# Making the weights of the last four tiles one tile later, and splitting the last store 320 to 192

## What was changed

`weigh` of tile 60 moves from behind dot 60 to behind dot 61, and so on to `weigh` of tile 62, which now stands behind dot 63; that of tile 63 is last. TensorE's and ScalarE's orders in the loop are unchanged. Of the last scaling and store VectorE and the first queue take 320 columns instead of 256, ScalarE and its queue 192.

```diff
+OUT_SP = 2 * P + 64
...
-        sp.dma_start(out[:, 0:2 * P], x1[:, 0:2 * P]).then_inc(out_done, 16)
+        sp.dma_start(out[:, 0:OUT_SP], x1[:, 0:OUT_SP]).then_inc(out_done, 16)
...
-        act.activation(x1[:, 2 * P:], xg[:, 2 * P:], ACT.Copy, scale=rstf).then_inc(fin_act, 1)
+        act.activation(x1[:, OUT_SP:], xg[:, OUT_SP:], ACT.Copy, scale=rstf).then_inc(fin_act, 1)
...
-        act.dma_start(out[:, 2 * P:], x1[:, 2 * P:]).then_inc(out_act_done, 16)
+        act.dma_start(out[:, OUT_SP:], x1[:, OUT_SP:]).then_inc(out_act_done, 16)
...
-            weigh(k)
+            if k < len(BATCHES) - SINGLES:
+                weigh(k)
+            elif k > len(BATCHES) - SINGLES:
+                weigh(k - 1)
...
+        weigh(len(BATCHES) - 1)
         dve.wait_ge(rw_done, 2)
...
-        dve.tensor_scalar(x1[:, 0:2 * P], xg[:, 0:2 * P], rstf, None, ALU.mult).then_inc(fin_done, 1)
+        dve.tensor_scalar(x1[:, 0:OUT_SP], xg[:, 0:OUT_SP], rstf, None, ALU.mult).then_inc(fin_done, 1)
```

## What the kernel has to compute

```python
# t tokens, 8 heads, 16 experts each: 128 experts a token, out of 16384
u = u_tab[eb]                                                  # gathered rows of 1024 float32
a = gelu(einsum('td,tkd->tk', hb, u), approximate=False) * gb  # one dot product an expert
x = x + einsum('tk,tkd->td', a, v_tab[eb])                     # rows v, weighted by a
out = x * rsqrt(mean(x * x, axis=-1) + 1e-6) * g_final
```

## Where the time went without the edit

| what | value |
|---|---|
| time of the kernel, median of 3 runs | 334.18 us (333.29 to 334.25) |
| profiled execution, slowest core (core 2) | 335.8 us |
| cores of that execution | 332.0 to 335.8 us |
| busy: TensorE, VectorE, ScalarE, GpSimd | 79%, 55%, 17%, 22% |
| chain that ended last: gathered rows, all DMA | 34%, 38% |
| last scaling, 256 columns each: VectorE, ScalarE | 0.35 us, 0.51 us |
| last stores issued, core 2: after VectorE's part, after ScalarE's | at 333.25 us, at 333.41 us |

### One profiled run, no edit

One profiled execution on the slowest core, in us unless ns is written; L12 is line 12 of the kernel. 1 busy time (PEld: TensorE's weight loads), 2 busy tenths in 40 slices (PEclk: granted clock), 3 DMA queues, 4 the chain that ended last, 5 costly groups with the idle time before them and its releaser, 6 DMA issues.

```text
span 335.8 us, 4612 instructions; the slowest of 8 cores (332.0 to 335.8 us)
## 1 busy us (share of the span) xinstructions
PE 265.4 (79%) x1604; PEld 128.3 (38%) x1604; DVE 184.1 (55%) x708; ACT 56.7 (17%) x114; POOL 75.5 (22%) x98
## 2 busy tenths in 40 slices
PE   8899999999999888857595797577786668658663
PEld 6898744688345534312232132111321112212110
DVE  2205499991411285788556874688444344444363
ACT  3242004024500331230004000030000000000003
POOL 2000036000030045132322233422422423233300
PEclk9879999999999988599979787977858977798599
DMA  6999999999999989999999999999999999999981
GB/s 171 277 343 329 333 341 332 330 339 332 333 329 338 327 280 322 331 333 338 335 332 339 327 335 336 346 321 332 339 331 325 347 335 334 344 338 340 317 288 39
DMA packets 16066, 106.89 MB, mean 318 GB/s; under 512 B 1798, under 2 KB 2310, under 8 KB 3756
## 3 DMA queue, kind: packets, MB, share of 16 engines
q0 software_dynamic: 9504, 67.11, 59.5%
q1 hardware_dynamic: 6252, 39.10, 35.4%
q10 hardware_dynamic: 288, 0.39, 0.3%
HBM read 106.33 MB, written 0.26 MB: 317 GB/s over the span
## 4 chain that ended last, share of the span: by engine, by line
PE 43%; DMA 38%; DVE 12%; issue 3%; ACT 2%; POOL 1%; SPq 0%; DVEq 0%; ACTq 0%
DMA rows<-table,idx 34%; PE psum L422 10%; PE psum L635 6%; DVE rows L1173 6%; PE psum L410 5%; PE psum L518 4%; PE psum L492 4%; DMA wslot<-weights 4%; PE psum L437 3%; PE psum L626 2%; PE psum L543 1%; PE psum L507 1%; PE psum L616 1%; DVE picked L1121 1%; POOL rows L844 1%
## 5 line engine op out<-in xcount | busy, mean ns | idle before, releaser
L1173 DVE SCALAR_TENSOR_TENSOR rows<-rows,psum 128x1024 f32<-128x1024 f32 x64 | 78.2, 1221 | 63.1 <-DMA rows<-table,idx 51.1
L626 PE MATMUL psum<-hsplit,sel 64*128 64x512 f32 x256 | 51.2, 487 | 54.1 <-DVEq L872 51.8
L844 POOL DMA_INDIRECT rows<-table,idx x62 | 58.8, 949 | 150.4 <-PE psum L635 118.4
L635 PE MATMUL psum<-rows,wide_w 128*32 128x512 f32 x512 | 82.1, 769 | 1.4 <-DVE wide_w L1186 0.7
L626 PEld LDWEIGHTS psum<-hsplit,sel 64*128 64x128 f32 x256 | 21.8, 207 | 98.1 <-DVEq L872 85.0
L786 ACT ACTIVATE ge<-dots 128x2 f32<-128x2 f32 (+1 forms) x34 | 6.9, 203 | 157.5 <-DVE rows L1173 153.3
L635 PEld LDWEIGHTS psum<-rows,wide_w 128*32 128x32 f32 x512 | 15.6, 128 | 44.0 <-issue 29.7
L942 DVE SCALAR_TENSOR_TENSOR cacc<-cpad,prm,cacc 128x64 f32<-128x64 f32 x120 | 30.2, 329 | 0.1
L410 PE MATMUL psum<-xT,wslot 128*128 128x96 f32 (+1 forms) x160 | 21.6, 303 | 1.1 <-DMA wslot<-weights 1.1
L410 PEld LDWEIGHTS psum<-xT,wslot 128*128 128x128 f32 x160 | 21.3, 219 | 2.1 <-DMA wslot<-weights 1.3
L422 PE MATMUL psum<-wslot,hT 128*64 128x512 f32 (+1 forms) x96 | 18.0, 524 | 0.0
(11 more groups left out here) (184 smaller groups left out, 228.0 us busy)
## 6 DMA issues: line engine op xcount, KB each, us to landing
wslot<-weights SPq DMA_DIRECT2D x33, 1024.0 KB, 20.7
xr<-xw SPq DMA_DIRECT2D x3, 512.0 KB, 16.0
wslot<-weights SPq DMA_DIRECT2D x2, 512.0 KB, 7.8
keyT<-keys SPq DMA_DIRECT2D x1, 1024.0 KB, 13.4
rows<-table,idx POOLq DMA_INDIRECT x62
xr<-xw SPq DMA_DIRECT2D x1, 256.0 KB, 4.4
xr<-xw ACTq DMA_DIRECT2D x1, 256.0 KB, 4.6
cst<-consts SPq DMA_DIRECT2D x1, 173.0 KB, 16.6
```

The source lines that it names most:

```text
L626: mm = pe.matmul(psum[:, BANK["BC", g][half], :], sel[tok, g % NT, :], hsplit[tok, part, :], start=(part == 0), stop=(part == 1))
L635: mm = pe.matmul(psum[q * 32:(q + 1) * 32, ACC, :], wide_w[:, g % Z_SLOTS, th, NT - 1 - n:NT - 1 - n + T // 2], rows[:, slot, 1, half * HD ...
L844: pool.indirect_dma_start(rows[:, g % G_SLOTS, :, :].rearrange("p a d -> p (a d)"), None, table, bass.IndirectOffsetOnAxis(idx[:, g // SNT ...
L1173: dve.scalar_tensor_tensor(u, u, 1.0, psum[:, b:b + 2, :].rearrange("p b d -> p (b d)"), ALU.mult, ALU.mult, accum_out=dots[:, g:g + 1]).t ...
```

## On the chip

Run time stayed within half a per cent, up by 0.45%.

The changed kernel takes 335.25 us (median of 20 runs) beside 334.15 us for the kernel before (20 runs). The measured ratio is 1.0045, 95% interval 1.0032 to 1.0058, or 1.5 us slower (0.0045 x 334.15); the medians themselves lie 1.1 us apart. The ratio leaves out one run of the kernel before, of 352.27 us, in a slower state that executions of this program sometimes fall into.

A forecast was written before the change was run, and what follows sets the result against it. Gathered rows bound the kernel up to tile 61, then a chain of compute from dot 61. Between +0.9 us and, at the half clock, +2.1 us it took +1.2 us: 335.3 us, range 333.9 to 336.6.

The forecast's parts named there:

- slower by over 0.3%: Whole kernel: the changed kernel takes over 0.3% longer than the kernel before; chance 0.55.
- The end of the kernel is a chain of compute from dot 61 on: Tail: gathered rows bound the kernel up to tile 61; then dots 61 to 63, V 63, norm and stores end it.
- V 60 waits for weights made after dot 61, BC 63 is behind it, and dot 63 gains nothing: TensorE's order: V 60 starts near 326.3, BC 63 ends near 328.1, dot 63 starts at 328.2 instead of 328.07.
- V 62 waits for dot 63 and V 63 queues behind it: Behind dot 63: V 62 starts near 329.8, V 63 ends at 331.9 instead of 331.03, +0.9 us.
- Some 0.8 us look free between the dots: Dot 61 to dot 63: 3.35 us where two dots of 1.22 would take 2.5; expected to be lost on TensorE.
- The other side that the prediction named: Tail: rows early and V matmuls overlapping let dots run back to back, 0.6 us shorter, 333.6 us; faster by over 0.3%: 0.08.
- The gap in front of V 60 drops TensorE to the half clock: TensorE, BC 62 to V 60: about 2.5 us idle, then V 60 at 1.8, BC 63 at 1.22 us; +2.1 us.
- The split of the store gives back under 0.1 us: Last stores: ScalarE's part, 0.51 us, gets shorter and VectorE's, 0.35 us, longer; under 0.1 us back.
- Something between the two: Whole tail: a value between +0.9 us and the half clock's +2.1 us, taken as +1.2 us.

## Looking back

### Why the prediction was right, and where it was off

The prediction was 335.3 us, +1.2 us, with slower by over 0.3% as the likeliest case. Measured were 335.25 us and a ratio of 1.0045 (1.0032 to 1.0058), +1.5 us by the ratio and +1.1 us by the medians. **The main cause: TensorE takes its jobs in order, and the weights come one dot later. V 60 stands ahead of BC 63, so it holds up BC 63 and with it dot 63, and leaves TensorE idle in front, after which half of the cores go on at the half clock. And V 62, which now waits for dot 63 to be done, runs straight in front of V 63 behind the last dot.** Over 16 cores of two executions each (for before: the kernel before and the one with the store's split alone), dot 61 to dot 63 grew from 3.61 to 4.18 us and the rest, to the square of the accumulator, from 3.41 to 3.82; together from 7.02 to 8.00. With BC 63 put ahead of V 60, and all else of the change kept, the first part fell to 3.33 us and the second stayed at 3.89 (eight cores), and the kernel took 1.0002 (0.9977 to 1.0028) of the time of the kernel before: within that interval the loss is gone.

Point by point:

- *The end of the kernel is a chain of compute from dot 61 on.* Right for the core that it was read from, and not the whole on others: dot 61 waits for its gathered rows on nearly every core of both kernels, and the time from there on grew, at its lowest over the cores, from 6.36 to 7.25 us. But the rows of the last two tiles still came in late: dots 62 or 63 of the kernel before waited 0.15 to 0.84 us for them on four cores of eight, and V 62 on seven, which the forecast had at nothing.
- *V 60 waits for weights made after dot 61, BC 63 is behind it, and dot 63 gains nothing.* Right, and nearly to the tenth: dot 61 to dot 63 was forecast at 3.48 us and measured at 3.51 on core 2 and on five more of 16 cores, the shortest of all, against 3.35 before.
- *V 62 waits for dot 63 and V 63 queues behind it; +0.9 us in all at the full clock.* Right: dot 63 to the square of the accumulator took 3.75 us instead of 3.01, and the whole stretch 7.25 instead of 6.36; 0.74 us of the 0.9 come from here and 0.16 from the dots. With BC 63 moved ahead this piece stays at 3.74, and 0.25 us from the dots pay for a part of it: 6.84 us at the lowest.
- *Some 0.8 us look free between the dots.* Mis-sized. I took dots to follow each other after their own 1.22 us. They came 1.55 us apart at best, 1.67 before, so two of them free 0.25 us and not 0.8. Behind a dot VectorE reads out the accumulator (0.08 us) and stands idle another 0.21 before the next instruction, since the program waits there for the end of the dot. The wait for GELU and the weights added only 0.12 us to that step. The other side that the prediction named, a chain shorter by 0.6 us, was out of reach for that reason. It changed nothing of the forecast, since that gain was to be lost anyway, but it is why the idea can hardly pay: with BC 63 out of the way too the kernel was level.
- *The gap in front of V 60 drops TensorE to the half clock; +2.1 us where it does.* The mechanism was right, the size a little low. On 8 of 16 cores BC 63 took 1.22 us instead of 0.73 (on none of 16 in the kernel before and the one with the store's split alone, where 3 cores had a half clock only in the last two V, behind 1.91 to 2.66 us of waiting for the rows of V 62, with 8.45 to 8.95 us), and there the stretch took 8.02 to 9.05 us, 7.25 to 7.84 on the other eight. The gap was forecast at 2.5 us on core 2; it was 0.79 us there, and 1.71 to 2.91 us on the eight cores with the long BC 63, against at most 1.49 us on seven of the others and 2.49 us on one, which kept the full clock. The prediction had V 62 and V 63 back at the full clock; on core 5 of the changed kernel the granted clock was 0.50, TensorE's level of 1.2 GHz, from V 60 at 320.8 to 325.8, so that V 62 began at it too: +2.2 us over the core's 6.81. That it is the gap was shown by filling it with matmuls whose sums nobody reads, 1.09 us of them: V 60 took 1.06 or 1.07 us on all eight cores. Three of these had 2.46 us or more between BC 62 and V 60; their stretch from dot 61 to the square took 7.46 us on average, where the eight such cores of the changed kernel took 8.50. Over all cores it was 7.52 instead of 8.00. The Trainium skill, TensorE: Matmul & The Clock Gate, "Part 1: The HAM clock gate", says that the throttled state is the default and activity releases it. The trace agrees as far as it goes: more activity, and nothing else, kept the granted clock at 1.00.
- *The split of the store gives back under 0.1 us.* Right: 0.05 us from the square to the last store's issue (2.32 to 2.27), and the split alone took 1.0000 (0.9979 to 1.0022) of the time before.

"Something between the two" was a guess at how many cores meet the half clock, and that the number came out so close is partly luck. The metric is the slowest of eight, which may more often be one of those, and that may be why +1.5 us was measured where the mean of the stretch grew by 0.98 us (7.02 to 8.00, 16 cores each); no run shows this by itself, and against the medians' +1.1 us there is little left to explain. Which of the two costs, order or clock, would be left alone can't be told from the ratios: the filled kernel's interval (0.9996 to 1.0052) includes both. The traces put it at 0.9 us for the order on every core, against the lowest tails, and 0.8 to 1.8 us more on those with the half clock, where on some late rows have a part (1.75 us of waiting on one core). With BC 63 ahead of V 60 the half clock cost little: the four cores that met it had 7.33 to 7.51 us, the other four 6.84 to 7.33. BC 63 ahead and the gap filled, both together, wasn't run. Putting the weights of one tile back didn't help: with those of tile 60 early the gap moved in front of V 61, five cores took 7.60 to 9.06 us from dot 61 to the square, and the ratio was 1.0029; with those of tile 62 early it was 1.0033.

### What to carry to other kernels

When an engine's instruction is moved later, look at who takes its result and what stands behind that one in the same engine's order: a job that waits at the head holds up the jobs behind it that are on the critical path. Move the two together, here BC 63 ahead of V 60; it took the loss away (a ratio of 1.0002), and it brought no gain. Size the gain by the distance between the starts of two such instructions with nothing between them, not by the duration of one. And work that fills a gap of TensorE may be worth more than its place in the chain: moved out, it can take the clock with it for the whole of a short tail.

### What the runs showed of the hardware that I had not expected

- The stretch at the half clock was not equally long. On core 5 of the changed kernel five jobs (V 60 to V 63 and BC 63) took 7.31 us; on core 3 of the kernel with BC 63 first the same five took 5.97, both with BC 63 at 1.22 us. I had forecast about 8.7 us of tail for such cores of that kernel, and none had more than 7.51.
- Whether a core met the half clock in the tail went with what it had done just before. Where the V jobs of tiles 58 and 59 had run at the full clock (1.92 us for 16 matmuls), TensorE then stood idle for 2.43 to 2.91 us and fell to the half clock on seven of eight cores; where they had taken 3.06 us and more it was behind with its work, had no long gap, and only one of eight fell.
- The idle time just in front of a job doesn't tell its clock. With 1.53 us of it V 60 ran at a granted clock of 1.00 in the filled kernel; with 1.27 us of it, and the weights of tile 60 alone put back, the V jobs on core 7 fell to 0.58 and took 4.58 us for three.
- An instruction behind a dot starts 1.45 us after the dot's start (322.00 less 320.55 on core 2 of the changed kernel), though the dot's own time is 1.22 us and its operands had long been there.
